# Down projections of a two-layer decoder step: eight block products per layer, added to SBUF group by group, against seven block products summed in PSUM

**Profiler page.** The page is one execution under the profiler, slowest core; times in us unless marked ns, Lnnn a source line. Parts: engine busy times, 40 slices in busy tenths (PEclk is TensorE's granted clock), DMA queues, the critical chain, the costliest instruction groups (busy, mean ns, idle before and its releaser), DMA issues.

```text
span 3029.2 us, 52682 instructions
## 1 busy us (share of the span) xinstructions
PE 2972.5 (98%) x21120; PEld 2847.2 (94%) x21120; DVE 1894.4 (63%) x2703; ACT 1012.2 (33%) x1711; POOL 783.2 (26%) x662
## 2 busy tenths in 40 slices
PE   8999999999999999999999999999999999999999
PEld 8999999999999999999978887669999999999998
DVE  5444266877787777453336666652767787766762
ACT  4111353222221116332235564443532222211262
POOL 1000004666650001000014651210146666300111
PEclk9999999999999999999999999999999999999999
DMA  3111112222232221123267976952212222322212
GB/s 111 43 44 46 43 50 65 76 72 82 72 123 87 86 94 42 43 102 112 96 162 177 201 136 216 397 228 101 71 50 72 86 71 72 112 109 91 73 49 73
DMA packets 248166, 305.56 MB, mean 101 GB/s; under 512 B 20853, under 2 KB 185717, under 8 KB 247682
## 3 DMA queue, kind: packets, MB, share of 16 engines
q1 hardware_dynamic: 223922, 222.59, 23.1%
q0 software_dynamic: 24016, 79.77, 8.6%
HBM read 238.47 MB, written 47.07 MB: 94 GB/s over the span
## 4 chain that ended last, share of the span: by engine, by line
PE 81%; DVE 4%; ACT 2%; issue 2%; DMA 0%; POOL 0%; DVEq 0%; ACTq 0%
PE psum L2841 20%; PE psum L2843 20%; PE psum L2842 20%; PE psum L2867 2%; PE psum L3476 2%; PE psum L3451 2%; PE psum L2861 2%; PE psum L2862 2%; PE psum L3436 1%; PE psum L3542 1%; PE psum L3437 1%; PE psum L3601 1%; PE psum L3404 1%; PE psum L3406 1%; PE psum L3405 1%
## 5 line engine op out<-in xcount | busy, mean ns | idle before, releaser
L2841 PE MATMUL psum<-xs_hi,form_high 128*128 128x272 f32 x1152 | 333.6, 290 | 10.9 <-DVE xs_lo L2252 10.9
L2843 PE MATMUL psum<-xs_hi,form_low 128*128 128x272 f32 x1152 | 334.1, 290 | 0.0
L2842 PE MATMUL psum<-xs_lo,form_high 128*128 128x272 f32 x1152 | 333.6, 290 | 0.0
L1168 ACT ACTIVATE w_hi<-raw 128x1024 fp32r<-128x1024 f32 x118 | 125.0, 1059 | 619.8 <-DVEq L1896 299.9
L2843 PE MATMUL psum<-hid_hi,w_lo 128*128 128x384 f32 (+1 forms) x1008 | 330.3, 328 | 0.0
L2841 PE MATMUL psum<-hid_hi,w_hi 128*128 128x384 f32 (+1 forms) x1008 | 329.9, 327 | 0.0
L2842 PE MATMUL psum<-hid_lo,w_hi 128*128 128x384 f32 (+1 forms) x1008 | 329.4, 327 | 0.0
L2383 DVE TENSOR_TENSOR y<-y,psum 128x384 f32<-128x384 f32 (+1 forms) x480 | 247.0, 530 | 117.1 <-PE psum L2843 116.6
L2861 PE MATMUL psum<-xs_hi,w_hi 128*128 128x384 f32 (+1 forms) x912 | 294.1, 327 | 0.0
L2862 PE MATMUL psum<-xs_hi,w_lo 128*128 128x384 f32 (+1 forms) x912 | 292.9, 326 | 0.0
L2841 PE MATMUL psum<-xs_hi,w_hi 128*128 128x384 f32 (+1 forms) x864 | 285.6, 330 | 0.2
(11 more groups left out here) (394 smaller groups left out, 7150.0 us busy)
## 6 DMA issues: line engine op xcount, KB each, us to landing
v_page<-in_cache_v POOLq DMA_DIRECT2D x64, 512.0 KB, 6.2
kpage<-in_cache_k SPq DMA_DIRECT2D x60, 512.0 KB, 7.5
hid_scratch<-gbuf SPq DMA_DIRECT2D x88, 272.0 KB, 2.1
hid_raw<-hid_scratch SPq DMA_DIRECT2D x22, 1088.0 KB, 5.2
raw<-in_w_down SPq DMA_DIRECT2D x42, 512.0 KB, 6.2
pair<-in_w_gate SPq DMA_DIRECT2D x36, 512.0 KB, 4.6
pair<-in_w_up SPq DMA_DIRECT2D x36, 512.0 KB, 4.9
raw<-in_w_in SPq DMA_DIRECT2D x24, 512.0 KB, 3.8
```

Of the source, the lines that this page charges most:

```text
L1168: A(out[:, :], src[:, :], ACT.Copy).then_inc(hi_ready, 1)
L2841: M(out, wh, xh, start=first, stop=False)
L2842: M(out, wh, xl, start=False, stop=False)
L2843: return M(out, wl, xh, start=False, stop=last)
```

**Timings so far.**

| | before |
|---|---|
| time, median of three | 3030.23 us |
| span of the profiled execution | 3029.2 us |
| TensorE matmul busy | 2972.5 us (98%), 21120 instructions |
| TensorE weight load busy | 2847.2 us (94%) |
| VectorE busy | 1894.4 us (63%) |
| ScalarE busy | 1012.2 us (33%) |
| GpSimd busy | 783.2 us (26%) |
| granted TensorE clock | 0.996 of full |
| DMA | 305.56 MB, mean 101 GB/s |

**Task.**

```python
D_MODEL, D_FF, DEPTH = 1024, 2816, 2
def swiglu(x, w_gate, w_up, w_down):
    return (jax.nn.silu(x @ w_gate) * (x @ w_up)) @ w_down
...
for i in range(DEPTH):
    ...                                   # short convolution (layer 0) or forgetting attention (layer 1)
    h = h + rmsnorm(swiglu(rmsnorm(h, norm_g[i, 2]), w_gate[i], w_up[i], w_down[i]), norm_g[i, 3])
    h = h + jax.nn.sigmoid(h @ w_ple_gate[i]) * (p[i] @ w_ple[i])
```

**Modification.** The down projection of a layer becomes a 2 by 2 by 2 block product: the output features in halves i (4 blocks of 128 each), the contraction in the even and the odd blocks of 128 hidden features (11 each), the tokens in halves of 544. Seven products replace the eight. For each of the 4 output blocks of a product, TensorE sums over all 11 contraction blocks in one pair of PSUM banks (272 columns each) before ScalarE (two of the products) or VectorE (five) takes it into `y`. The four weight sums that the products need are formed ahead by GpSimd, from loads of `w_down`, and stored in a DRAM scratch: those of layer 0 during the input projection, those of layer 1 from the end of the embedding product of layer 0 on. VectorE waits for these stores before the last quarter of the input projection's output blocks, and again before the forget values behind `k`. The moving sums are formed product by product: GpSimd makes the first step from tiles in SBUF or loaded again, VectorE the second step in two products. The squares for the norm are taken by half blocks.

```diff
+KSUBS = ((0, 4), (4, 4), (8, 3))
+DN_STEPS = 4 * len(KSUBS)
+DN_SUBS = PRODUCTS * DN_STEPS
+DN_RAWS, DN_HIS, DN_LANDS = 6, 4, 3
+DN_ORDER = (R11, R12, F3, F2, R22, F1, F4)
+DN_KEPT = (0, 2)
+DN_TAKEN = (1, 3, 4, 5, 6)
...
+    wsum_dram = nc.dram_tensor("wsum_scratch", [2, 4, 4, P, GROUPS * P], F32).ap()
...
# SyncE: one weight tile for each product p, output block m and part ks of the contraction
+                def weights_in(sub):
+                    (p, m, ks), n = sub_of(sub), DN_SUBS * layer + sub
+                    (k0, nk), j = KSUBS[ks], DN_ORDER[p]
+                    if sub >= 2 + DN_RAWS:
+                        sp.wait_ge(dn_used, DN_USED0 + DN_SUBS * layer + sub - DN_RAWS + 1)
...
+                    if j in DN_BLOCK:
+                        sp.dma_start(tile.rearrange("p (k n) -> p k n", k=nk), down_block(wd, *DN_BLOCK[j], m, k0, nk))\
+                            .then_inc(dn_landed[sub % DN_LANDS], 16)
                     else:
...
+                        sp.dma_start(tile, wsum_dram[layer, DN_SUM[j], m, :, k0 * P:(k0 + nk) * P])\
+                            .then_inc(dn_landed[sub % DN_LANDS], 16)
...
# GpSimd
+                def formed(p, k):
+                    out = moving_raw(p, k)
...
+                    G_TT(out, out, other, ALU.add if p == 3 else ALU.subtract).then_inc(moving_first, 1)
...
+            def down_sums(layer, sets):
...
+                def sums_out(x):
+                    m, (k0, nk), r, turn = batch(x)
+                    a11, a12, a21, a22 = (t[:, 0:nk * P] for t in wsum[sets[r]])
...
+                    G_TT(a21, a11, a21, ALU.subtract).then_inc(wsum_made, 1)
...
+                    G_TT(a22, a22, a21, ALU.subtract).then_inc(wsum_made, 1)
...
+                    G_TT(a11, a22, a11, ALU.add).then_inc(wsum_made, 1)
+                    G_TT(a12, a12, a22, ALU.subtract).then_inc(wsum_made, 1)
...
+                    for f, t in enumerate((a21, a22, a11, a12)):
+                        pool.dma_start(wsum_dram[layer, f, m, :, k0 * P:(k0 + nk) * P], t).then_inc(wsum_stored[r], 16)
+                sums_in(0)
+                for x in range(SUM_BATCHES):
+                    if x + 1 < SUM_BATCHES:
+                        sums_in(x + 1)
+                    sums_out(x)
...
+            down_sums(0, (0, 1))
...
+            pool.wait_ge(acc_ready, emb_item(0, C - 1, NT - 1) + 1)
+            down_sums(1, (0, 2))
# VectorE
-                    if blk == dblk:
-                        V.tensor_copy(yy, acc(m, t)).then_inc(acc_free, 1)
...
-                        TT(yy, yy, acc(m, t), ALU.add).then_inc(acc_free, 1)
...
+                def tile_second(p, k):
+                    dve.wait_ge(moving_first, FIRST0 + formed_count(layer, p, k))
+                    TT(moving_raw(p, k), moving_raw(p, k), moving_lo(p - 1, k).bitcast(F32),
+                       ALU.add if p == 3 else ALU.subtract).then_inc(moving_second, 1)
+                def tile_low(p, k):
+                    dve.wait_ge(moving_hi_ready, MOVING_HI0 + tile_count(layer, p, k))
+                    TT(moving_lo(p, k), moving_raw(p, k), moving_hi(p, k).bitcast(F32), ALU.subtract)\
+                        .then_inc(moving_lo_ready, 1)
...
+            for r in range(2):
+                dve.wait_ge(wsum_stored[r], 64 * SUM_BATCHES)
             for t, (t0, n) in enumerate(TILES):
                 dve.wait_ge(f_acc, t + 1)
# TensorE
-                                for c in range(2):
-                                    wh, wl = weights(n + s, slice(c * 512 + m * P, c * 512 + (m + 1) * P))
-                                    ins = three(acc(m, t), wh, wl, hid_hi[r][:, c, t0:t0 + nn], hid_lo[r][:, c, t0:t0 + nn],
-                                                c == 0, c == 1)
...
+                    for step in range(DN_SUBS):
+                        (p, m, ks), i = sub_of(step), step % DN_STEPS
+                        k0, nk = KSUBS[ks]
+                        wh, wl, b = dn_hi_of(layer, step), dn_lo_of(layer, step), down_pair(p, m)
+                        pe.wait_ge(dn_lo_ready, DN_LO0 + DN_SUBS * layer + step + 1)
+                        if m == 0:
+                            pe.wait_ge(moving_lo_ready, MOVING_LO0 + tile_count(layer, p, k0 + nk - 1))
+                        if ks == 0:
+                            pe.wait_ge(*bank_free(p, m))
+                        for k in range(k0, k0 + nk):
+                            wc = slice((k - k0) * P, (k - k0 + 1) * P)
+                            xh, xl = moving_hi(p, k), moving_lo(p, k)
+                            for side in range(2):
+                                n = slice(QUAD * side, QUAD * side + QUAD)
+                                ins = three(psum[:, 2 * b + side, 0:QUAD], wh[:, wc], wl[:, wc],
+                                            xh[:, 0, n], xl[:, 0, n], k == 0, k == GROUPS - 1)
+                        ins.then_inc(dn_used, 1)
```

More of the change, by code:

```diff
@@ L60, with _turns @@
 HLS = 2
+def _turns(slab):
+    return 22 * ((slab >= SLAB0["pp0"]) + (slab >= SLAB0["pp1"]))
+RAW_SLOT = [(n + _turns(n)) % RAWS for n in range(SLABS)]
+HI_SLOT = [(n + _turns(n)) % HLS for n in range(SLABS)]
+RAW_COUNT = [16 * RAW_SLOT[:n + 1].count(RAW_SLOT[n]) for n in range(SLABS)]
 ACCS = 2 * NT
@@ L162, in trunk @@
     sig_part = sb("sig_part", [P, HALF], F32, A_G + 15232)
[L163 to L166, removed]
+    odd_hi = sb("odd_hi", [P, 8, HALF], F32R, A_G)
+    odd_lo = sb("odd_lo", [P, 8, HALF], F32R, A_G + 17408)
+    odd_raw = sb("odd_raw", [P, 8, HALF], F32, A_G + 17408)
+    wsum_at = (A_G + 26112, A_Y + 26112, A_G + 17408)
+    wsum = [[sb(f"wsum{i}_{q}", [P, 512], F32, at + 2048 * q) for q in range(4)] for i, at in enumerate(wsum_at)]
     act = sb("act", [P, T], F32, A_STG)
@@ L185, in form_buffers @@
         n0 = SLAB0[f"ffn{layer}"] + 4
-        a, b, c = (A_RAW + 4096 * ((n0 + i) % RAWS) for i in range(3))
+        a, b, c = (A_RAW + 4096 * RAW_SLOT[n0 + i - RAWS] for i in range(3))
         pairs = ((A_STG, A_STG + 4096), (a, A_WH + 4096))
@@ L203, in trunk, with down_buffers @@
     BUFS = [form_buffers(layer) for layer in range(2)]
[L204 to L207, removed]
+    def down_buffers(layer):
+        n0 = SLAB0[f"ffn{layer}"] + 1
+        raw_at = [A_RAW + 4096 * RAW_SLOT[n0 + i // 2] + 2048 * (i % 2) for i in range(DN_RAWS)]
+        hi_at = [A_WH + 4096, A_WH + 6144, A_WH, A_WH + 2048]
+        first = [A_STG, A_STG + 4096]
+        raws = [sb(f"dn_raw{layer}_{i}", [P, 512], F32, at) for i, at in enumerate(first + raw_at)]
+        los = [sb(f"dn_lo{layer}_{i}", [P, 512], F32R, at) for i, at in enumerate(first + raw_at)]
+        his = [sb(f"dn_hi{layer}_{i}", [P, 512], F32R, at)
+               for i, at in enumerate([at + 2048 for at in first] + hi_at)]
+        return raws, los, his
@@ new lines, in trunk, with dn_tile, dn_raw_of, dn_lo_of @@
+    DOWN = [down_buffers(layer) for layer in range(2)]
+    def dn_tile(tiles, sub, ring):
+        return tiles[sub if sub < 2 else 2 + (sub - 2) % ring]
+    def dn_raw_of(layer, sub):
+        return dn_tile(DOWN[layer][0], sub, DN_RAWS)
+    def dn_lo_of(layer, sub):
+        return dn_tile(DOWN[layer][1], sub, DN_RAWS)
+    def dn_hi_of(layer, sub):
+        return dn_tile(DOWN[layer][2], sub, DN_HIS)
+    def moving_at(p, k0, n, even, odd, side):
+        if k0 < 8:
+            return odd[:, k0:k0 + n, :] if p % 2 else even[:, k0:k0 + n, 0:HALF]
+        c0 = k0 - 8 + 3 * (p % 2)
+        return side[:, c0:c0 + n, HALF:T]
@@ new lines, in moving_hi, with moving_lo, moving_raw, other_raw @@
+    def moving_hi(p, k):
+        return moving_at(p, k, 1, xs_hi, odd_hi, xs_hi)
+    def moving_lo(p, k):
+        return moving_at(p, k, 1, xs_lo, odd_lo, xs_lo)
+    def moving_raw(p, k0, n=1):
+        return moving_at(p, k0, n, xs_low, odd_raw, xs_low)
+    def other_raw(a, n):
+        return (y_mix, xs_low)[a % 2][:, 6:6 + n, HALF:T]
+    def y_part(i, m, side):
+        return y[:, 4 * i + m, HALF * side:HALF * side + HALF]
+    def square_tile(i):
+        if i < 8:
+            return rbB[:, HALF * (i % 2):HALF * (i % 2) + HALF]
+        return y_mix[:, 6 + i % 2, HALF:T]
@@ L377, in trunk @@
         KEY_PAGES = 16 * NB
-        hid_landed = [sem(f"hid_landed{i}") for i in range(HIDS)]
-        act_ready, hid_hi_ready, hid_ready = sem("act_ready"), sem("hid_hi_ready"), sem("hid_ready")
+        act_ready = sem("act_ready")
+        wsum_landed, WSUM_LANDED0 = (vec_landed, page_landed[NTB - 1]), (64, 16)
+        wsum_made, WSUM_MADE0 = vec_tr, 1
+        dn_landed = [sem(f"dn_landed{i}") for i in range(DN_LANDS)]
+        moving_landed = [sem(f"moving_landed{i}") for i in range(len(KSUBS))]
+        dn_hi_ready, DN_HI0 = x_squared, NTB
+        dn_lo_ready, DN_LO0 = x_ready, NT + 1
+        dn_used, DN_USED0 = x_row, NT
+        moving_first, FIRST0 = conv_tr, 2
+        moving_second, SECOND0 = conv_rows_done, 2
+        moving_hi_ready, MOVING_HI0 = x_std, NT
```

(194 more changed lines are left out.)

391 lines of the change are left out of this document (222 added, 169 removed).

**Predicted.** The prediction took TensorE to bound the kernel in the down projections: 3030 us less 62 for cheaper matmuls, plus 12 for stalls (4 per layer) and layer 1's weight sums (4), gives 2980 us, range 2962 to 3008.

**Effect.** Run time went up by 0.87%.

| | before | changed |
|---|---|---|
| time, median | 3032.04 us (4 runs) | 3058.03 us (4 runs) |
| ratio, 95% interval | | 1.0087, 1.0072 to 1.0101 |
| span of the profiled execution | 3029.2 us | 3055.0 us |
| TensorE matmul busy | 2972.5 us | 2937.2 us |
| GpSimd busy | 783.2 us | 1212.9 us |

The account below looks back on a forecast made before the run.

Parts of the forecast that it names:

- The price of the matmuls: Down projection: 1848 matmuls of 272 columns at 125.0 ns, 231 us a layer for 262, saving 62 us in both layers.
- I take 4 us of stall per layer: Down projections: TensorE waits 4 us per layer for the engines that feed it.
- VectorE's slowdown: Down projection: beside GpSimd, VectorE's sums of SBUF tiles slow, making 33 to 40 us in two products of each layer.
- 33 to 40 us of VectorE's work: Two products of each layer: 25 us undisturbed becomes 33 to 40 us while GpSimd runs; a product lasts 33 us.
- the prediction's price of 1.3 us: VectorE's sums of SBUF tiles go to 1.3 us for 544 elements while GpSimd runs.
- The weight sums of layer 1: All must be stored before the forget values at 1390 us; 180 us, about what is there; 4 us more charged.
- The strongest way to a slower kernel: Five of seven products underfed, 50 us, and layer 1 weight sums 30 us late: 3048 us; slower had chance 0.06.

**Why the prediction was wrong.**

The forecast was 2980 us, faster; the kernel took 3058.03 us against 3032.04 us, slower. **The main cause:** TensorE was left without split tiles in the new down projections, for two reasons of like size. Weight tiles were stuck in SyncE's order behind 3 MB of moving loads, and VectorE, which splits all tiles, was slowed 2.6 times by GpSimd's sums beside it. Spreading the loads alone gave back 30 us (3028.15 us), taking nearly all of GpSimd's moving sums away alone gave back 35 us (3023.23 us), both together 75 us (2982.97 us).

1. **The price of the matmuls was right.** The prediction took 1848 matmuls of 272 columns at 125.0 ns, 231 us a layer for 262. Undisturbed windows of the changed kernel have 242 in 30 us, 124 ns. With both disturbances removed a layer's stage ran in 236.5 and 239.4 us, where before it took 264.4 us. That this run's 2982.97 us comes so near the forecast of 2980 us is in part luck: its stretch to the forget values is 12.9 us longer than before, for which the forecast had 4 us, and the way from the last down matmul to the embedding tiles is 9.6 us shorter in both layers together, for which it had nothing.

2. **The step that failed first: "I take 4 us of stall per layer".** That was the whole charge for the engines and loads that feed TensorE. Against 231 us of matmuls the stage measured 273.7 us: 43 us a layer. In layer 0, TensorE waited for 28 us of it, 27 of them for splits of VectorE. Most of the rest is the clock: over the stage it averaged 0.96 where before it was 1.00, some 11 us of 273.7, an estimate from these numbers. From 1070 to 1080 us TensorE was busy for 2.8 us and the granted clock averaged 0.70, which mixes its levels of 1.2 and 2.4 GHz; in the next 10 us TensorE was busy throughout, at 0.78, and started 65 matmuls; in the 10 us after that the clock was 1.00 and it started 82.

3. **The order of the loads was not in the sum at all.** The prediction counted engines that compute and no transfer in the down stage. The whole stage asks for only 174 GB/s on average, which looks harmless, yet the loads come in bursts. A weight tile issued at 973.79 us behind three moving loads landed at 984.7 us, against 3.0 us in the median; SyncE had also held it back behind the moving loads' own wait for VectorE. Issuing it ahead and the moving loads two steps of 2 to 3 us apart took 14 us from the stage of layer 0 (273.7 to 259.6 us), and 30 us from the kernel. How much of that is the wait in the order and how much the bytes ahead was not told apart.

4. **VectorE's slowdown was named but mis-sized.** The prediction had 33 to 40 us of VectorE's work in two products of each layer, which last 33 us, and still charged only 4 us. A sum of two SBUF tiles of 544 elements takes 0.72 us alone and 1.87 us beside GpSimd, and the prediction's price of 1.3 us was a mean over disturbed and undisturbed ones (0.71 to 1.94 us in the kernel before). A total per product also hides when the work is due: while GpSimd sums one tile after another, VectorE needs 5.4 us for a round of one weight split and two moving operations, TensorE uses up a weight tile in 2.3 to 3.0 us (18 or 24 matmuls), and the time that it waits is lost even if VectorE has less to do later in the product. Twenty more GpSimd sums per layer, on tiles that nobody waits for, cost 31 us (2982.97 to 3013.69 us), with VectorE idle for GpSimd only 4.2 us in layer 0, so this cost is not that GpSimd's own results come late. The Trainium skill's page "SBUF — State Buffer", section "Who interferes with whom", says that a VectorE instruction with two SBUF inputs contends with a GpSimd instruction that reads SBUF, and one with a single SBUF input, outside the 2-port modes, does not. The traces agree: amid the same GpSimd work, sums that read PSUM for one operand stay at 0.71 us, and those of two SBUF tiles take 1.87 us.

5. **The weight sums of layer 1: right in kind, small in size, wrong in manner.** The prediction feared that they would end too late for the forget values and took 4 us. They did not end too late: the last store was issued at 1390.0 us, the forget values came at 1406.8 us, and what VectorE waited for there was TensorE. The stretch between the embedding and the forget values still grew by 12.3 us. Most of the loss sits at 1300 to 1320 us, where the next stage can't start until VectorE has split its tiles and GpSimd's sums slow it (eight weight splits take 5.29 us, 2.19 us before). Cut to 32 columns the sums gave back 8.7 us of that stretch and 6.6 us of the time (3051.46 us).

6. **The strongest way to a slower kernel was named with the right engines.** It gave 3048 us for VectorE and GpSimd slowing each other and late weight sums, and had a chance of 0.06. Its sizes were off: it had 50 us for the two engines in the down projections, where cutting GpSimd's moving sums gave back 35 us, and 30 us for the late weight sums, where cutting them gave back 6.6 us. The time went beyond it since the order of the loads, worth 30 us alone, came on top.

**What to carry to other kernels.**

When a product scheme swaps TensorE time for sums, price the sums at the speed that two engines have side by side (here 1.87 us, not 0.72), for one round of what VectorE does per weight tile (here 5.4 us), and compare that with TensorE's time for the tile (here 2.3 to 3.0 us). Then walk through each queue's order: a small tile that is needed in one step must not be issued behind a bulk load that is needed a stage later, nor behind that load's wait. Each of these cured alone leaves the kernel near where it was (3023 to 3028 us for 3031); only both together show the gain (2983 us), and GpSimd's share of it was measured by leaving out sums that the result needs.

**What the runs showed of the hardware.**

- The slowdown of VectorE beside GpSimd is strong and steady for sums of two SBUF tiles: 0.72 us alone, 1.86 to 1.89 us for 544 elements beside ten GpSimd sums that ran one after the other for 17 us. That is VectorE's own 0.72 us plus some 1.1 us for each. GpSimd pays less: five of its sums of 544 elements took 6.57 us in the changed kernel while VectorE stood idle, 1.3 us each, and those beside VectorE 1.7 us each.
- A matmul of 272 columns costs 124 to 125 ns, and one of the kernel before, with 363 columns on average, 165.6 ns, so seven products for eight save 12% of this stage and not the full eighth.
